# One depthwise-convolution tap moves from VectorE to ScalarE, and VectorE's second tap takes ScalarE's first product as its addend

### Which function is being tuned?

```python
def conformer_conv(x, prev, w_in, b_in, w_dw, b_dw, g_n, b_n, w_out, b_out):
    a, gate = jnp.split(x @ w_in + b_in, 2, axis=-1)
    u = a * jax.nn.sigmoid(gate)
    u, new_prev = causal_dwconv(u, prev, w_dw, b_dw)   # 31 taps for each of 2048 features
    u = jax.nn.silu(layer_norm(u, g_n, b_n))
    return u @ w_out + b_out, new_prev
```

### What does the change do?

ScalarE writes 13 products in place of 12 and VectorE runs 18 taps in place of 19. ScalarE's first product now also adds the convolution's bias, which VectorE's first tap added before; GpSimd no longer reads that product, so it still makes 11 additions (and TensorE sums 12 products for the last tile). VectorE's first tap now subtracts the mean of the first tile, and its second tap adds ScalarE's first product, for which it waits.

```diff
@@ -57,9 +57,9 @@
 QSCALE = float(HD ** -0.5)
 BATCHES = [(0, 1), (1, 2), (2, 4), (4, 8), (8, 12), (12, 16)]
 NBT = len(BATCHES)
-POOL_TAPS = 12
-POOL_ADDS = POOL_TAPS - 1
-DVE_TAPS = CW - POOL_TAPS
+PRODUCTS = 13
+POOL_ADDS = PRODUCTS - 2
+DVE_TAPS = CW - PRODUCTS
 MASKED = 1e35
 TX = T + 2
 DEFERRED = 7
@@ -147,7 +147,7 @@
                 nc.sbuf_tensor("u_pad", [P, HIST + T], F32) as u_pad, \
                 nc.sbuf_tensor("u_seg", [P, NSEG, SEGW], F32) as u_seg, \
                 nc.sbuf_tensor("hist", [P, KD, NB, HIST], F32) as hist, \
-                nc.sbuf_tensor("prods", [P, POOL_TAPS, T], F32) as prods:
+                nc.sbuf_tensor("prods", [P, PRODUCTS, T], F32) as prods:
             pass
         with nc.sbuf_tensor("k_t", [P, 2, T], F32) as k_t, \
                 nc.sbuf_tensor("kc_t", [P, 2, NB, WINDOW], F32) as kc_t, \
@@ -333,11 +333,11 @@
         def _(pool):
             def conv_taps(i):
 
-                for n in range(1, POOL_TAPS):
-
-                    pool.wait_ge(prod_ready, POOL_TAPS * i + n + 1)
-                    if n > 1:
-                        pool.wait_ge(pool_taps, POOL_ADDS * i + n - 1)
+                for n in range(2, PRODUCTS):
+
+                    pool.wait_ge(prod_ready, PRODUCTS * i + n + 1)
+                    if n > 2:
+                        pool.wait_ge(pool_taps, POOL_ADDS * i + n - 2)
                     pool.tensor_tensor(prods[:, n, :], prods[:, n, :], prods[:, n - 1, :], ALU.add
                                        ).then_inc(pool_taps, 1)
 
@@ -510,10 +510,10 @@
 
             def sum_products():
 
-                for n in range(POOL_TAPS):
-                    pe.wait_ge(prod_ready, POOL_TAPS * (KD - 1) + n + 1)
-                    pe.matmul(pt[0][:, 0:T], ident, prods[:, n, :], start=(n == 0),
-                              stop=(n == POOL_TAPS - 1)).then_inc(products_summed, 1)
+                for n in range(1, PRODUCTS):
+                    pe.wait_ge(prod_ready, PRODUCTS * (KD - 1) + n + 1)
+                    pe.matmul(pt[0][:, 0:T], ident, prods[:, n, :], start=(n == 1),
+                              stop=(n == PRODUCTS - 1)).then_inc(products_summed, 1)
 
 
             add_moments(KD - 2, between=sum_products)
@@ -858,7 +858,7 @@
 
 
                     act.wait_ge(dve_taps, DVE_TAPS * i)
-                    act.wait_ge(prod_ready, POOL_TAPS * i)
+                    act.wait_ge(prod_ready, PRODUCTS * i)
                     act.wait_ge(state_saved, 16 * i)
                 if isinstance(i, int):
 
@@ -872,15 +872,21 @@
                 act.wait_ge(useg_built, i + 1)
                 act.dma_start(io["conv_state_out"][:, i], u_seg[:, PSEG - 1:NSEG, SEG:SEGW]).then_inc(state_saved, 16)
 
-                for n in range(POOL_TAPS):
+                for n in range(PRODUCTS):
                     tap = DVE_TAPS + n
-                    if not first and n < POOL_TAPS - 1:
-
-                        act.wait_ge(pool_taps, POOL_ADDS * (i - 1) + n + 1)
+                    product = prods[:, n, :].rearrange("p (s q) -> p s q", q=SEG)
+                    if n == 0:
+
+                        act.activation(product, u_seg[:, :, tap:tap + SEG], ACT.Identity, bias=par("b_dw")[:, i, :],
+                                       scale=par("w_dw")[:, i, tap:tap + 1]).then_inc(prod_ready, 1)
+                        continue
+                    if not first and n < PRODUCTS - 1:
+
+                        act.wait_ge(pool_taps, POOL_ADDS * (i - 1) + n)
                     elif not first:
 
                         act.wait_ge(parts_joined, i)
-                    act.activation(prods[:, n, :].rearrange("p (s q) -> p s q", q=SEG), u_seg[:, :, tap:tap + SEG],
+                    act.activation(product, u_seg[:, :, tap:tap + SEG],
                                    ACT.Identity, scale=par("w_dw")[:, i, tap:tap + 1]).then_inc(prod_ready, 1)
                 if end:
                     split_next(p, i, 1, end, chunks=(0,))
@@ -900,9 +906,9 @@
 
             act.activation(rstd[:, 0:1], const("eps"), ACT.Sqrt)
 
-            act.wait_ge(products_summed, POOL_TAPS)
+            act.wait_ge(products_summed, PRODUCTS - 1)
             act.wait_ge(shifted, KD - 1)
-            act.copy(prods[:, POOL_TAPS - 1, :], pt[0][:, 0:T]).then_inc(sum_taken, 1)
+            act.copy(prods[:, PRODUCTS - 1, :], pt[0][:, 0:T]).then_inc(sum_taken, 1)
             conv_square(KD - 1)
             norm(0, conv_y, ACT.Silu, "norm_g", "norm_b", 0, after[p.name], RHS_CONV)
 
@@ -1329,16 +1335,19 @@
                 sums = [b[:, 0:T].rearrange("p (s q) -> p s q", q=SEG) for b in sc]
                 w = par("w_dw")[:, i, :]
                 steps = DVE_TAPS * i
-                dve.tensor_scalar(sums[0], u_seg[:, :, 0:SEG], w[:, 0:1], par("b_dw")[:, i, :], ALU.mult, ALU.add
-                                  ).then_inc(dve_taps, 1)
                 if first:
-                    dve.tensor_scalar(sums[1], u_seg[:, :, 1:1 + SEG], w[:, 1:2], None, ALU.mult).then_inc(dve_taps, 1)
+                    dve.tensor_scalar(sums[0], u_seg[:, :, 0:SEG], w[:, 0:1], None, ALU.mult).then_inc(dve_taps, 1)
                 else:
 
                     dve.wait_ge(shifted, i)
                     tile_mean = pt[1][:, 0:T].rearrange("p (s q) -> p s q", q=SEG)
-                    dve.scalar_tensor_tensor(sums[1], u_seg[:, :, 1:1 + SEG], w[:, 1:2], tile_mean,
+                    dve.scalar_tensor_tensor(sums[0], u_seg[:, :, 0:SEG], w[:, 0:1], tile_mean,
                                              ALU.mult, ALU.subtract).then_inc(dve_taps, 1)
+
+                dve.wait_ge(prod_ready, PRODUCTS * i + 1)
+                dve.scalar_tensor_tensor(sums[1], u_seg[:, :, 1:1 + SEG], w[:, 1:2],
+                                         prods[:, 0, :].rearrange("p (s q) -> p s q", q=SEG),
+                                         ALU.mult, ALU.add).then_inc(dve_taps, 1)
                 for tap in range(2, DVE_TAPS):
                     dst = sums[tap % 2]
 
@@ -1362,7 +1371,7 @@
                     dve.wait_ge(sum_taken, 1)
                 else:
                     dve.wait_ge(pool_taps, POOL_ADDS * (i + 1))
-                dve.tensor_tensor(conv_y[:, i, :], sc[0][:, 0:T], prods[:, POOL_TAPS - 1, :], ALU.add
+                dve.tensor_tensor(conv_y[:, i, :], sc[0][:, 0:T], prods[:, PRODUCTS - 1, :], ALU.add
                                   ).then_inc(parts_joined, 1)
                 dve.wait_ge(parts_joined, i + 1)
                 dve.tensor_tensor(conv_y[:, i, :], sc[1][:, 0:T], conv_y[:, i, :], ALU.add).then_inc(done, 1)
```

### What did one profiled run look like?

One profiled execution on the slowest core, in us unless ns is written; L12 is line 12 of the kernel. 1 busy time (PEld: TensorE's weight loads), 2 busy tenths in 40 slices (PEclk: granted clock), 3 DMA queues, 4 the chain that ended last, 5 costly groups with the idle time before them and its releaser, 6 DMA issues.

```text
span 2650.7 us, 49016 instructions
## 1 busy us (share of the span) xinstructions
PE 2583.1 (97%) x17558; PEld 2540.4 (96%) x17558; DVE 1587.8 (60%) x2440; ACT 1179.2 (44%) x2007; POOL 176.3 (7%) x179
## 2 busy tenths in 40 slices
PE   8999799999999999999999999999999999999996
PEld 8999699999999999999998889999999999999996
DVE  7999867754533444455567876885544335444555
ACT  6887644543422334343344554554433223343333
POOL 3777000000000000000000000000000000000000
PEclk9999899999999999999999999999999999999998
DMA  8444344444444344445443223444445434444542
GB/s 277 143 136 135 97 144 143 141 144 155 163 153 146 130 154 144 152 167 165 146 153 105 87 72 125 157 140 157 144 154 172 147 129 145 154 143 154 174 143 81
DMA packets 119681, 382.52 MB, mean 144 GB/s; under 512 B 29985, under 2 KB 30369, under 8 KB 119329
## 3 DMA queue, kind: packets, MB, share of 16 engines
q1 hardware_dynamic: 99936, 373.20, 42.3%
q0 software_dynamic: 992, 6.25, 0.7%
q10 hardware_dynamic: 18688, 2.21, 0.6%
HBM read 375.32 MB, written 8.27 MB: 145 GB/s over the span
## 4 chain that ended last, share of the span: by engine, by line
PE 83%; DVE 9%; issue 5%; ACT 2%; DMA 1%; DVEq 1%; POOL 0%; ACTq 0%; SPq 0%; POOLq 0%
PE acc L393 27%; PE acc L395 26%; PE acc L394 26%; DVE w_lo L1155 2%; DVE sc L1346 2%; DMA w_raw<-in_w_in 1%; ACT w_hi L742 0%; POOL prods L341 0%; DVEq L1345 0%; PE acc L419 0%; PE sc L585 0%; PE acc L420 0%; PE acc L421 0%; DVE xr L1390 0%; DVE u_pad L1323 0%
## 5 line engine op out<-in xcount | busy, mean ns | idle before, releaser
L393 PE MATMUL acc<-xh,w_hi 128*128 128x320 f32 (+1 forms) x3648 | 1133.5, 311 | 9.7 <-DVE w_lo L1155 5.7
L395 PE MATMUL acc<-xh,w_lo 128*128 128x320 f32 (+1 forms) x3648 | 1131.3, 310 | 0.0
L394 PE MATMUL acc<-xl,w_hi 128*128 128x320 f32 (+1 forms) x3648 | 1126.8, 309 | 0.0
L742 ACT CAST w_hi<-w_raw 128x1024 fp32r<-128x1024 f32 (+2 forms) x680 | 704.8, 1072 | 520.4 <-PE acc L395 503.4
L1155 DVE TENSOR_TENSOR w_lo<-w_raw,w_hi 128x1024 fp32r<-128x1024 f32 (+2 forms) x680 | 835.5, 1268 | 158.0 <-ACT w_hi L742 158.0
L393 PEld LDWEIGHTS acc<-xh,w_hi 128*128 128x128 f32 x3648 | 686.9, 188 | 23.9 <-DVE w_lo L1155 12.2
L395 PEld LDWEIGHTS acc<-xh,w_lo 128*128 128x128 f32 x3648 | 688.6, 189 | 0.0
L394 PEld LDWEIGHTS acc<-xl,w_hi 128*128 128x128 f32 x3648 | 686.7, 188 | 0.5
L393 PE MATMUL acc<-h_split,w_hi 128*128 128x320 f32 x1408 | 435.3, 309 | 0.0
L394 PE MATMUL acc<-h_split,w_hi 128*128 128x320 f32 x1408 | 434.4, 309 | 0.0
L395 PE MATMUL acc<-h_split,w_lo 128*128 128x320 f32 x1408 | 434.4, 308 | 0.0
(11 more groups left out here) (221 smaller groups left out, 1833.2 us busy)
## 6 DMA issues: line engine op xcount, KB each, us to landing
w_raw<-in_up SPq DMA_DIRECT2D x352, 512.0 KB, 4.2
w_raw<-in_down SPq DMA_DIRECT2D x128, 704.0 KB, 4.8
w_raw<-in_w_in SPq DMA_DIRECT2D x64, 512.0 KB, 5.4
w_raw<-in_w_out SPq DMA_DIRECT2D x32, 512.0 KB, 4.4
w_raw<-in_w_q SPq DMA_DIRECT2D x32, 512.0 KB, 4.4
w_raw<-in_w_o SPq DMA_DIRECT2D x64, 256.0 KB, 2.8
w_raw<-in_w_kv SPq DMA_DIRECT2D x8, 512.0 KB, 4.1
out_y<-xr SPq DMA_DIRECT2D x4, 640.0 KB, 2.9
```

The source lines that it names most:

```text
L393: pe.matmul(out, wh, hi[:, k, 0:width], start=first, stop=False)
L394: pe.matmul(out, wh, lo[:, k, 0:width], start=False, stop=False)
L395: mm = pe.matmul(out, wl, hi[:, k, 0:width], start=False, stop=last)
L742: act.copy(w_hi[:, slot, 0:n], w_raw[:, slot, 0:n]).then_inc(hi_ready, 1)
```

### What were the times without the change?

| what | value |
|---|---|
| time, median of 3 runs | 2651.91 us (2651.78 to 2653.94) |
| span of the profiled execution | 2650.7 us |
| busy over the span: TensorE, VectorE, ScalarE, GpSimd | 2583.1, 1587.8, 1179.2, 176.3 us |
| stretch 160 to 180 us: TensorE, VectorE, ScalarE, GpSimd busy | 19.66, 19.96, 16.77, 15.34 of 20 us |
| starts of VectorE's first and second tap for the tile in that stretch | 159.48 and 160.00 us |
| stretch 1000 to 1020 us: TensorE, VectorE, ScalarE, GpSimd busy | 20.00, 10.42, 8.69, 0 of 20 us |

### Faster or slower?

The kernel needs nearly the same time, 0.14% more.

| what | before | after |
|---|---|---|
| time, median of 20 executions each | 2653.11 us (2650.68 to 2655.37) | 2656.83 us (2653.47 to 2659.08) |
| ratio after to before | | 1.0014, 95% interval 1.0008 to 1.0020 |
| span of the profiled execution | 2650.7 us | 2652.4 us |
| busy: TensorE, VectorE, ScalarE, GpSimd | 2583.1, 1587.8, 1179.2, 176.3 us | 2584.0, 1584.6, 1187.2, 183.0 us |
| one tile, gate to gate, mean of ten (sixth to sixteenth gate) | 15.74 us | 15.94 us |

The kernel became slower, by 3.7 us or 0.14%. VectorE's busy time fell by 3.2 us and the time rose all the same. GpSimd's busy time rose by 6.7 us, although it still makes 165 additions.

What follows compares the result with a forecast made beforehand. VectorE was taken to set the first projection's pace, with TensorE close behind. Over 14 tiles a 4.2 us gain, less 0.5 us at the phase's end, gave -3.7 us: 2648.2 us, range 2645.0 to 2652.0.

Steps and rivals of the forecast that it cites:

- The tap removed: In VectorE's chain in the first projection, one instruction goes; worth about 0.52 us of the 15.75 us loop.
- The first tap's wait for the join: On VectorE, the first tap can no longer start under the join's end; estimated to give back 0.1 us.
- The product as an addend: VectorE's second tap waits for ScalarE's first product; should cost nothing, since ScalarE is ahead.
- The remainders: VectorE's remainders take 0.31 us more each beside GpSimd; its end almost 0.9 us later puts back about 0.2 us.
- The sum of a tile: Net gain in the first projection: 0.52 - 0.1 - 0.2, or 0.2 to 0.4 us a tile.
- The end of the phase: At the first projection's end the chain runs through ScalarE's products; a thirteenth adds 0.49 us.
- TensorE's limit: TensorE's waits for the weight remainder cap the gain at 0.42 us a pair; that bound is about 2646 us.
- The way to the other side: GpSimd's additions stretch beside the remainders, ending after VectorE reaches the join; 14 tiles grow 0.4 us each, 2658 us.

### Why was the prediction wrong?

Forecast was a gain of 3.7 us, from 2651.91 to 2648.2 us, with "no change" likeliest; measured was a loss of 3.7 us, 2656.83 against 2653.11 us.

**The main cause: the tap taken from VectorE was worth 0.50 us a tile, and two losses came with it that together are larger: 0.31 us from the wait that now stands ahead of the first tap, and 0.37 us on the mean from collisions between GpSimd's additions and VectorE's instructions.** Neither loss alone reaches 0.50 us. Runs show that the collisions decide: with the wait in place and one of GpSimd's eleven additions left out (the output then lacks that product), the tile of the changed kernel is 15.46 in place of 15.94 us and its time 2649.0 us, below the 2653.0 us that the kernel before took beside it; with five left out it is 2638.2 us. With the wait taken off the first tap, and the tap that reads the product run ahead of GpSimd, the tile fell only to 15.83 us, as a new collision took most of the gain.

The Trainium skill, "GPSIMD Engine Reference", section "Key points", names the partners of a collision: GpSimd shares its SBUF interfaces with VectorE, with contention for VectorE instructions that have two SBUF inputs. The trace agrees: the remainder (two SBUF inputs) goes from 1.22 to 1.90 us beside an addition, the tap that adds the product from 0.55 to 0.83 us, while the taps that add to a sum in PSUM stay at 0.55 us beside the same additions.

The steps in turn:

- **The tap removed.** Forecast -0.52 us a tile; the taps up to the remainders went from 8.77 to 8.27 us where nothing collided. Right.
- **The first tap's wait for the join.** Forecast 0.1 us, from the overlap of two taps. This is the term that was furthest off: measured 0.31 us, from 0.41 us between the join's second addition and the tap to 0.72 us, 0.23 us of it idle. The lost overlap was priced about right (a wait inside the join costs some 0.11 us); the register operation behind the wait, which before ran under the join, was left out. That this operation is the rest is read from the trace's records, not shown by a run.
- **The product as an addend.** Forecast to cost nothing, and put at nothing by looking at the wait alone. It was ready in time, but the tap that reads it has two SBUF inputs, and in every second tile it met GpSimd's first addition: 0.27 to 0.28 us, 0.14 us a tile on the mean. A missed term.
- **The remainders.** Forecast 0.2 us a tile: GpSimd would end almost 0.9 us later against VectorE, and each remainder beside it was charged 0.31 us in proportion. GpSimd did end 0.9 us later on the mean (0.81 us beyond the gate before; 2.64 and 0.81 us in turn now). The net cost was 0.23 us: the pair behind the gate took 3.26 us in place of 2.57 in every second tile, 0.35 us a tile on the mean, and the pair behind the taps gave 0.12 us back. The size was right by luck, for the picture was wrong: the cost comes in turns and not in shares. An addition that starts during a remainder waits for its end, and the next remainder then waits for most of that addition, 0.67 of its 0.88 us.
- **The sum of a tile.** Measured are -0.50 for the tap, +0.31 for the wait, +0.14 for the product, +0.35 for the pair behind the gate and -0.12 for the pair behind the taps (3.11 us to 2.99 us from its start to the gate): +0.18 us, against +0.20 us on the gates (15.74 to 15.94). The prediction's own terms, 0.52 - 0.1 - 0.2, give a gain of 0.22 us; it wrote 0.2 to 0.4 us and went on with 0.3, for which no term stands. Of the 0.42 us between -0.22 and +0.20, 0.21 are the wait and 0.14 the product.
- **The end of the phase.** Forecast +0.49 us, one more product on ScalarE. Measured +0.98 us. In both runs with additions left out, where GpSimd is done in time, it is +0.64 and +0.67 us; the rest comes with the wait of the join of the tile before the last for GpSimd, 1.30 us in place of 0.36.
- **TensorE's limit.** Forecast at 0.42 us a tile; with only six additions, where TensorE does set the pace, it lay 0.57 us below before. In the changed kernel VectorE did not wait for TensorE at any gate from the sixth on.

The way to the other side that was named, GpSimd ending after VectorE reaches the join, happened only at the tile before the last; in the others VectorE reached the join later than GpSimd's end, and the tile came out alternating between 15.46 and 16.42 us.

The two profiled executions differ by 1.7 us in their spans: the ten tiles from the sixth gate on cost 2.0 us and the end of the phase 1.0 us, while the sixth gate came 1.1 us sooner in the changed kernel (107.27 and 108.37 us) and the rest of the program was 0.2 us shorter. Why the first tiles were faster was not taken apart. Fourteen tiles at +0.2 us and +1.0 us at the end would make 3.8 us, close to the 3.7 us between the medians, but that is an agreement by luck: the first tiles did not lose, and about half of the 3.7 us goes with a granted clock that was lower by 0.001 in the median.

A delay of GpSimd by one product is not the whole of it. In the kernel before, that delay alone brought an alternation too (14.92 and 16.59 us) but left the mean tile at 15.75 us, because the pair behind the taps ran at 2.35 us there. What remains open is whether the kernel with the wait taken off the first tap, at 2655.2 us, differs from the kernel before (ratio 0.9998 to 1.0016).

### What carries over to other kernels?

Where VectorE and GpSimd run side by side, list VectorE's instructions with two SBUF inputs and see in the timeline which of GpSimd's instructions they meet: here a meeting cost a remainder 0.67 us of an addition's 0.88 us. An engine that VectorE hardly ever waits for by name (GpSimd, busy for 15.34 of 20 us in this phase) can so lengthen VectorE's round: one addition less on it was worth 0.48 us a tile, about as much as the tap taken from VectorE (0.50 us). When a wait is moved to an instruction right behind the one it waits for, count the register operations that then stand behind the wait as well as the lost overlap. When an instruction is taken out of a loop, work out anew where the other engine's last instructions fall in the next round, for two rounds at least.

### What did the runs show that was not expected?

- A loop of fixed work settled into a period of two rounds (15.46 and 16.42 us), with all waits alike in every second round. The mean over even and odd rounds is what counts; one tile of the timeline would have shown a gain or a loss.
- Who waits is settled by a tenth of a microsecond. An addition that starts 0.10 us ahead of two remainders in a row took 3.19 us and held up neither (1.22 us for the first; the pair 2.35 us). One that starts 0.19 us ahead of a remainder, in the kernel with the wait taken off the first tap, took 0.86 us and held it up (1.76 us). One that starts 0.25 us after the first remainder took 1.73 us and held up the second (1.89 us).
- A wait of VectorE for its own instruction just ahead is not free here. The join's second addition, which waits for the first, starts 0.03 us after its end, and a tap without such a wait starts 0.09 us before the end of the tap ahead (0.55 us long, 0.46 us apart). The Trainium skill, "VectorE: DVE Perf Modes", section "The DRAIN you can't avoid", reports for a chain of eight copies that a semaphore after each cost nothing extra; in this loop it costs about 0.1 us.
